# Evacuating a first tile before splitting the next weight slab, and moving a wait into the sum that needs it

## The diff under test

There are two edits.

1. In the expert stage, in the pair `i` = 0, ACT no longer waits for tile 0 and splits slab 2 before the two Silus. It waits for tile 0, applies Silu to it, splits slab 2, and then goes on to tile 1.
2. Second products no longer wait at their start for all hidden tiles. They wait at the start for all but the last two, and inside the first sum they wait for the last but one ahead of the step that reads it, and for the last ahead of its step. This is done in `ffn` (through the new argument `late` of `slab`) and in the experts.

```diff
             def slab(s, t, b_hi, b_lo, ..., order=range(KT), late=None):
...
                     for kt in range(kk):
+                        if late is not None and c == 0 and kt >= kk - 2:
+                            pe.wait_ge(prod_lo, late - kk + kt + 1)
                         w = (slice(None), kt, slice(c * P, c * P + P))
...
-                    pe.wait_ge(prod_lo, p)
+                    pe.wait_ge(prod_lo, p - 2)
                     with pe.Fori(0, 2) as i:
                         for c in range(2):
-                            slab(s + c, t + 2 * c, fh_hi, fh_lo, kk=hidden, it=i, sstep=2, tstep=4)
+                            slab(s + c, t + 2 * c, fh_hi, fh_lo, kk=hidden, it=i, sstep=2, tstep=4, late=None if c else p)
...
                         if n == 0:
-                            pe.wait_ge(prod_lo, j * 8 + (P_MOE + 8))
+                            pe.wait_ge(prod_lo, j * 8 + (P_MOE + 6))
...
                             for f in range(8):
+                                if n == 0 and sl == 0 and f >= 6:
+                                    pe.wait_ge(prod_lo, j * 8 + (P_MOE + f + 1))
...
                 def item(j, last):
                     for i in range(4):
                         t = T_W13 + 4 * i
-                        act.wait_ge(tile_done, j * ITEM_TILES + (t if i else t + 1))
-                        hi_item(j, 2 * i + 2)
+                        if i:
+                            act.wait_ge(tile_done, j * ITEM_TILES + t)
+                            hi_item(j, 2 * i + 2)
                         for m in range(2):
                             act.wait_ge(tile_done, j * ITEM_TILES + (t + m + 1))
                             A(tA(m, CAP), pp[(t + m) % 2][:, 0:CAP], ACT.Silu).then_inc(tile_free[(t + m) % 2], 1)
+                            if i == 0 and m == 0:
+                                hi_item(j, 2)
```

More of the change, by code:

```diff
@@ L611, in three, with slab @@
                 return ins
-            def slab(s, t, b_hi, b_lo, n=TOK, kk=KT, it=0, sstep=0, tstep=0, ready=None, order=range(KT)):
+            def slab(s, t, b_hi, b_lo, n=TOK, kk=KT, it=0, sstep=0, tstep=0, ready=None, order=range(KT), late=None):
                 if ready is not None:
```

## The computation

```python
def swiglu(h, w1, w3, w2):                       # layer 0, hidden width 2816
    return (jax.nn.silu(h @ w1) * (h @ w3)) @ w2

def moe_swiglu(h, router_w, router_b, w1, w3, w2):   # layer 1, top 2 of 8 experts
    ...
    hid = jax.nn.silu(jnp.einsum('nd,edf->enf', t, w1)) * jnp.einsum('nd,edf->enf', t, w3)
    hid = hid * dense_g.T.astype(hid.dtype)[:, :, None]
    return jnp.einsum('enf,efd->nd', hid, w2).reshape(b, s, d)
```

## Where the time went without the edit

| | us |
|---|---|
| median of 3 runs | 1968.56 (1968.44 to 1970.23) |
| the profiled execution | 1969.62 |
| its span, first to last instruction | 1967.8 |
| PE busy | 1744.9 (89%) |
| DVE busy | 1162.0 (59%) |
| ACT busy | 649.0 (33%) |

### Profiler output for the unedited kernel

The page is one execution under the profiler, slowest core; times in us unless marked ns, Lnnn a source line. Parts: engine busy times, 40 slices in busy tenths (PEclk is TensorE's granted clock), DMA queues, the critical chain, the costliest instruction groups (busy, mean ns, idle before and its releaser), DMA issues.

```text
span 1967.8 us, 29448 instructions
## 1 busy us (share of the span) xinstructions
PE 1744.9 (89%) x11709; PEld 1589.2 (81%) x11709; DVE 1162.0 (59%) x1460; ACT 649.0 (33%) x769; POOL 259.3 (13%) x265
## 2 busy tenths in 40 slices
PE   0599689879999999997888989699999999999996
PEld 0599345779999999997864659588998998998996
DVE  7947567885465666658534663545555555655563
ACT  2221145233311211123322441543444344444431
POOL 3000102320000000003010123130110110110100
PEclk9999689889999999998995989889999999999998
DMA  8244000223344443433110001455555565565552
GB/s 345 70 155 143 20 0 1 86 86 129 101 137 147 149 150 128 160 128 98 65 44 3 0 0 65 179 180 177 203 184 175 200 198 168 208 193 174 208 187 60
DMA packets 45320, 251.13 MB, mean 128 GB/s; under 512 B 5516, under 2 KB 6172, under 8 KB 23888
## 3 DMA queue, kind: packets, MB, share of 16 engines
q1 hardware_dynamic: 28176, 192.17, 26.9%
q0 software_dynamic: 16512, 57.93, 10.1%
q10 hardware_dynamic: 576, 0.26, 0.0%
HBM read 236.68 MB, written 13.72 MB: 127 GB/s over the span
## 4 chain that ended last, share of the span: by engine, by line
PE 79%; DVE 9%; issue 6%; ACT 4%; DMA 1%; POOL 1%; ACTq 0%; DVEq 0%; SPq 0%; POOLq 0%
PE pp L610 55%; PE popr L610 5%; PE pm L610 5%; PE popr L773 4%; DVE popr L1225 3%; PE pp L876 2%; PE pp L727 1%; PE pm L708 1%; PE popr L713 1%; PE pm L753 1%; PE popr L770 1%; PE pm L756 1%; DVE tmpB L1252 1%; PE pm L700 1%; DVE h_lo L1270 1%
## 5 line engine op out<-in xcount | busy, mean ns | idle before, releaser
L1568 DVE TENSOR_TENSOR w_lo<-raw,w_hi 128x2048 fp32r<-128x2048 f32 x108 | 247.4, 2291 | 191.9 <-ACT w_hi L1136 191.9
L610 PE MATMUL pp<-g_hi,w_hi 128*128 128x192 f32 x1152 | 322.4, 280 | 21.3 <-ACT tmpA L1151 19.2
L610 PE MATMUL pp<-g_lo,w_hi 128*128 128x192 f32 x1152 | 321.4, 279 | 0.0
L610 PE MATMUL pp<-g_hi,w_lo 128*128 128x192 f32 x1152 | 321.3, 279 | 0.0
L610 PE MATMUL pp<-h_hi,w_hi 128*128 128x320 f32 x1152 | 267.2, 314 | 49.6 <-DVE h_lo L1270 44.8
L610 PE MATMUL pp<-h_lo,w_hi 128*128 128x320 f32 x1152 | 265.6, 312 | 0.0
L610 PE MATMUL pp<-h_hi,w_lo 128*128 128x320 f32 x1152 | 265.1, 312 | 0.0
L610 PEld LDWEIGHTS pp<-g_hi,w_hi 128*128 128x128 f32 x1152 | 227.4, 197 | 22.8 <-issue 22.8
L610 PEld LDWEIGHTS pp<-h_hi,w_hi 128*128 128x128 f32 x1152 | 195.3, 191 | 52.8 <-issue 51.6
L610 PEld LDWEIGHTS pp<-g_lo,w_hi 128*128 128x128 f32 x1152 | 227.6, 198 | 0.0
L610 PEld LDWEIGHTS pp<-g_hi,w_lo 128*128 128x128 f32 x1152 | 227.4, 197 | 0.0
(11 more groups left out here) (237 smaller groups left out, 3064.6 us busy)
## 6 DMA issues: line engine op xcount, KB each, us to landing
raw<-in_ws SPq DMA_DIRECT2D x164, 1024.0 KB, 4.8
modraw<-in_wmod POOLq DMA_DIRECT2D x80, 512.0 KB, 3.6
mod_first<-in_wmod SPq DMA_DIRECT2D x4, 2048.0 KB, 19.7
out_y<-six SPq DMA_DIRECT2D x7, 512.0 KB, 3.4
xT<-in_xT SPq DMA_DIRECT2D x1, 2560.0 KB, 20.3
token_rows<-tok SPq DMA_DIRECT2D x5, 512.0 KB, 2.6
mixer<-in_mixer SPq DMA_DIRECT2D x1, 1497.0 KB, 25.2
scond<-in_cond SPq DMA_DIRECT2D x1, 1024.0 KB, 5.1
```

The lines of the kernel that those rows point to most:

```text
L610: ins = mm(out[:, at_bank(lo, hi)], x, y[:, lo:hi], start=f, stop=end)
L1568: V.tensor_tensor(w_lo[b][:], raw[b][:], w_hi[b][:].bitcast(F32), ALU.subtract).then_inc(w_lo_done, 1)
```

## On the chip

The kernel now needs 2.6% less time.

The changed kernel takes 1917.87 us (median of 4 executions, 1911.57 to 1920.42) against 1968.71 for the kernel before (1968.44 to 1970.23). The ratio is 0.974, with a 95% interval of 0.972 to 0.976: faster by 2.6%. The profiled execution took 1916.90 us, with a span of 1915.1; the one of before had 1967.8. So the traces differ by 52.7 us, where the forecast's sum was 54.2.

The account below looks back on a forecast made before the run. PE, busy 89% of the span, bounds the kernel, so only its stops and slow clock save time: 18.0 + 9.8 - 1.6 + 13.2 + 10.0 + 4.8 = 54.2 us, forecast 1914.5 us, range 1907 to 1928.

Parts of the forecast that it names:

- The second table load: Items' rounds: one of two 1.28 us loads goes, the other runs before tile 0 ends; items 1 to 7 save 18.0 us.
- some 0.3 us to spare: Items, tile 4: DVE's product frees its PSUM pair at 7.6 us, PE wants it at 7.86.
- The three groups of waits: PE's waits said to go: 8 of 2.4 us for a first Silu, 9 of 1.3 for `e_lo`, 3 of 3.2 for `fh_lo`.
- forecast 69.3: Items from item 2 to the last, 74.7 us apart before, should be 69.3 us apart.
- the overlap that the prediction adds to each wait: At each removed PE wait, 0.16 or 0.17 us is gained beyond the idle time.
- a wait in the sums: Experts' second product: each of 9 items gains 1.31 + 0.16 = 1.47 us, 13.2 us in all.
- The dense mixer gave 14.6 of 14.8: Dense mixer: three waits of 3.2 us go, 10.0 us, and slow clock behind them, 4.8 us.
- the rivals that the traces could show: Table load stays behind wait 0.10; clock still falls 0.13; added waits bare weight loads 0.03; slab transfers bound 0.03.
- a slab transfer: Rival in the items: slab transfers become the bound, collisions cost 2 us an item, 1928 us; chance 0.03.
- The clock is 1.00: PE's clock should be 1.00 from item 1 to the end of the products.
- The term that was mis-sized: Item 0: tile 4 starts no earlier, PE waits some 4 us there, and a clock fall behind it loses 1.6 us.
- the one row it had, 1.63: Items: 14 tiles took 39.40 us with a clock fall, 37.77 without; six falls priced at 1.63 us give 9.8.

Follow-up runs that it names:

- the early load alone: The kernel before, old order, with one Silu on a single element at each item's start, result unused; 1943.78 us, ratio 0.988.
- the three parts: The kernel before with one part each: Silu first (1943.05 us), the expert sums alone (1962.52 us), the dense sums alone (1958.51 us).
- the expert sums alone: The kernel before with only the waits moved inside the experts' second product; 1962.52 us, ratio 0.996.
- the split behind both Silus: The changed kernel with slab 2's split after both Silus instead of between them; 1940.03 us, ratio 0.983.
- the table load behind the wait: The changed kernel with a second wait, met long before, between the wait for tile 0 and the first Silu; median 1924.00 us, ratio 0.976.
- a wait at every step: The changed kernel with 56 more waits, met long before, in each item's second product, 504 in all; 1917.82 us, ratio 0.973.
- slab 3 early: The changed kernel with item 0's slab 3 loaded by SP before its wait for the item numbers; 1911.26 us, ratio 0.970.
- the dense sums alone: The kernel before with only the waits moved inside the dense mixer's second product; 1958.51 us, ratio 0.994.

## Afterwards

### Why the prediction was right

**The mechanism, step by step.** The second table load went and the first ran ahead of tile 0, as the earlier trace rows had it for the dense loop; the early load alone gives as much as the edit. Tile 2 started on its beat, and tile 4 with some 0.3 us to spare; the two kernels that use up this spare time pay 1.98 and 0.67 us an item, where the order of ACT and DVE gave 1.9 and 0.58. The three groups of waits are gone. Items 1 to 7 are 69.12 us apart, forecast 69.3. The difference lies in the overlap that the prediction adds to each wait, 0.16 or 0.17 us. It is 0.26: the first w2 slab takes 5.61 us where it took 5.87 behind its wait, and 288 matmuls take 32.40 behind a wait, against 288 x 42.86 / 384 = 32.15 without one. So a wait in the sums gave 1.57 an item and not 1.47. The dense mixer gave 14.6 of 14.8. None of the rivals that the traces could show is there. No engine waits for a slab transfer in items 1 to 8, though the start of item 2 now moves 243 GB/s at a share of 0.95, where the prediction read 0.60. The clock is 1.00 over 455 us of the dense mixer and over 483.8 us of the items.

**The term that was mis-sized** is item 0's: "the clock, which now falls within tiles 2 and 3, will fall behind tile 4: 1.6 us lost." The place and the wait (3.1 us here, 4.1 to 4.6 in five of the experiments, forecast some 4) were right. But the fall took 35.55 - 32.40 = 3.15 us; 32.40 is what the same 288 matmuls take behind a wait without a fall. The prediction priced every fall with the one row it had, 1.63, and there are falls of twice that. The difference, 1.5 us, is what item 0 is off by in the table.

**What the sum did not have** is that falls come and go in stages that the change leaves alone. The stretch from the dense mixer to item 0 is 2.2 us longer; one group of 20 matmuls at 1001.27, told of below, alone takes 2.7 more. The start is 1.3 us shorter. The prediction allowed for this in its range ("1.6 us each"), not in its sum. The forecast has too little time for the dense mixer, this stretch and item 0 (3.9 us together) and too much for the start and the items (2.4 us). That the sum comes within 1.5 us of the traces is thus in part luck. Such falls probably make a part of the spread of executions, 8.9 us in 4 of the changed kernel; the kernel before has 1.8 in 4, but 10.0 in 9 and 7.2 in 11 of the two later batches. No run here shows how much.

**Parts and whole.** Alone, the three parts give 26.9, 7.4 and 11.4 us, 45.7 in all, and together 50.8. By the times alone the 5.1 us between them are not clear of noise, since each of the four is known to 3 to 5 us either way. The traces show the rest: the waits add up. The falls of the clock don't: they belong to the waits that remain, and in the trace of the expert sums alone, which keeps the 2.4 us wait in each item, the falls behind it cost 7.8 us more once another stop, the 1.3 us one, was taken away. Why a fall grows when another stop is taken away stays open.

### What to carry to other kernels

Look for table loads inside loop bodies: where a round begins with a Copy and goes on to a Silu, it may pay for two loads, and reordering the first two or touching the function early removes one and hides the other. Put a wait for operands at the step of the sum that reads them; a met wait cost PE nothing here. Then follow the next thing that is late, with its margin in tenths of a us, and treat the first round of a loop as a case of its own: here another transfer held it, and moving that was worth a further 6.5 us.

### What the runs showed of the hardware that was not expected

The clock's falls differ in size. Behind the same 2.4 us wait the tiles lost 0, 1.6 or some 3.2 us, and behind the 1.9 us stops of the split behind both Silus the same three. Behind item 0's waits of 4.1 to 4.6 us, in five experiments, they lost 2.0 to 2.2. There a part of the slow stretch fell into the wait, where it costs nothing: with the split behind both Silus the clock was already 0.50 in the last 2.4 us of the wait, while in the changed kernel it was still 1.00 ahead of tile 4, and the tiles lost 3.15. The windows show it (the split behind both Silus first, then the changed kernel; both lie in item 0's wait, with PE idle):

```profile
1292.20:1294.60 2.40, 0.00 (x0) 0.00 (x0) 2.40 (x3) 0.00 (x0) 0.00 (x0) 0.50 0.75 280
```

```profile
1287.20:1289.90 2.70, 0.00 (x0) 0.00 (x0) 2.37 (x2) 0.29 (x1) 0.00 (x0) 1.00 0.99 419
```

A group that no edit touches shows falls of several sizes too, in the chain of after:

```profile
1001.27 8.25 PE pm L702 x20
```

These 20 matmuls took 5.56 us in the kernel before and in the three others with its dense mixer. Of the six kernels with the changed dense mixer, the one with the table load behind the wait has 5.56 as well; the others have 7.07 and 7.10 (a wait at every step, the split behind both Silus), and 8.21 to 8.25 (the changed kernel, slab 3 early, the dense sums alone). In the changed kernel their mean clock is 0.67, in the kernel before 1.00. It may be that the edit ahead of this group has a part in that; one trace of each kernel doesn't show it. The same group of layer 0 lies ahead of every edit, and it too took 6.84 us in the kernel before, 8.03 in the changed kernel and 6.97 to 8.49 in the others.

The place of a table load depends on the waits in front of its instruction: behind one wait it ran ahead of that wait (0.2 us of idle time before 8 loads), behind two it ran after the first (48.0 us). The semaphores that the trace keeps beside each instruction show the order. With one wait the Silu itself carries it (at 1423.89 in the changed kernel), and the load stands in front of the Silu without a wait of its own. With two, a short register instruction at 1419.69 carries the first, the load follows at 1419.76, and the Silu carries the second. The Copy in the kernel before is of this form: the register instruction with the wait for tile 0 at 1441.78, the load at 1441.85, then the Copy with its wait for the slab.
